# Output weights with a place for each block, gate weights loaded behind the last values, and the first up/gate products made in the merge stage

## Chip, cores and metric

One core of one Trainium2 chip. The metric is the device time of one execution of the kernel in microseconds (us); three runs are given by their median. The profile is one further execution, recorded by the hardware profiler.

## What is computed

One inference step of a hybrid decoder layer, on 256 prompt tokens and 32 sample tokens (8 sequences of 4). Two attention mixers (NSA and Fox) run side by side, are merged with sigmoid gates, and a feed-forward with a causal convolution follows. The parts that matter here:

```python
def merge_branches(x, o_cmp, o_sel, o_win, ng, o_fox, ga, gb, p):
    o_a = ng[..., 0:1] * o_cmp + ng[..., 1:2] * o_sel + ng[..., 2:3] * o_win
    ya = jnp.einsum('bte,ed->btd', o_a.reshape(B, T, D_QA), p['w_o_a'])
    yb = jnp.einsum('bte,ed->btd', o_fox.reshape(B, T, D_FOX), p['w_o_b'])
    return x + jnp.einsum('bte,ed->btd', ga * ya + gb * yb, p['w_out'])

def conv_ffn(h, prev_rows, p):
    hn = rms_norm(h, p['norm_ffn_g'])
    u = jnp.einsum('btd,df->btf', hn, p['w_up'])
    g = jnp.einsum('btd,df->btf', hn, p['w_gate'])
    ue = jnp.concatenate([prev_rows.astype(u.dtype), u], axis=1)
    uc = p['conv_b'] + sum(p['conv_w'][k] * ue[:, k:k + T] for k in range(CONV_W))
    y = jnp.einsum('btf,fd->btd', jax.nn.gelu(uc) * g, p['w_down'])
```

`ga` and `gb` are sigmoids of columns of the input projection. The model width D is 1024, the feed-forward width FF is 3072, all data are float32.

## The kernel before

The kernel is a row of stages (tokens, project, heads, prompt, compress, NSA decode, Fox decode, merge, feed-forward), each a block in which every engine has its own written-out order of instructions, tied together by semaphores; between two stages all engines meet at a barrier. P is 128, KD is 8 (blocks of the model width), NTOK is 288 (256 prompt and 32 sample columns).

**Products in three parts.** `product` (lines 222 to 229) multiplies two operands of which each is held as a high and a low half of type float32r (fp32r): high by high (L227), the first operand's high by the second's low (L228) and its low by the second's high (L229). `split_high` (L215) is a ScalarE copy that rounds to the high half, `split_low` (L220) a VectorE subtraction that gives the low half. In the gate, up/gate and w_o products the weights are the stationary operand and the tokens the moving one, so that a product has as many columns as tokens (288). In the out and down products the tokens are stationary and 512 weight columns move. Plain float32 products need no split.

**End of Fox decode** (`stage_fox_decode`). Keys and values of the past come as tiles of 1 MB each, gathered by GpSimd's queue into a ring of eight; the order is written out (`fox_order`), and `slot` gives the ring place and the semaphore value of a tile. TensorE makes logits, turns, and value products (`values`, L1589), each waiting for its tile on `ring_in`. SP waits for all logits (`qk`) and then issues the first block of the merge's gate columns and of w_o (`load_gates`, L1744; `load_wo`, L1750). ScalarE's last work is the high half of those gate weights. VectorE makes their low half and, behind it in its order, scales the rows out of the second half (L1733), which TensorE turns (L1599) and VectorE adds up (L1737).

**Merge** (`stage_merge`). Eight steps n, one block of 128 output columns each: 2 x 8 gate products and 2 x 4 w_o products on TensorE, sigmoid on ScalarE, multiplication and sum on VectorE. Weights have two slots; SP loads a slot when VectorE has made the low halves of what it held (`w_low`). Behind the steps come the out products: eight blocks k of w_out (512 KB each), each split into halves that lie in places that the gate and w_o weights have left (`wt_free` says after how many merge sums). The blocks arrive in R = 4 row tiles `wt[k % R]`; block k >= 4 waits for `wt_done`, a count of pairs of blocks with whose sample products TensorE is done:

```python
for k in range(KD):
    if k >= R:
        sp.wait_ge(wt_done, (k - R) // 2 + 1)
    sp.dma_start(wt[k % R][:, :], d["w_out"][0, k * P:(k + 1) * P, :]).then_inc(wt_in[k % R], 16)
```

TensorE makes token tile 0 over all k, both halves n of the columns (`out_products(0, n, k)`), and after each odd k the sample products of a pair (L1906, plain float32). After k = 5 it turns the conv taps and the conv state (L1911, L1913), which SP loads in front of the last four blocks. Then it makes tile 1: n = 0, then n = 1, eight k each, and between them the fold of the sample sums (after (0,3), L1922), the turns of the normed tile 0 (after (1,3), L1890) and of the sample rows (after (1,6)). Each `tile_done` lets VectorE add x and square (`add`), ScalarE take the root, VectorE norm (`norm`); TensorE turns the normed rows, ScalarE and VectorE split them into `hTh` and `hTl`. The last turns are those of tile 1 (g = 2, 3); nothing else is left for TensorE by then. Before the norms ScalarE and VectorE also split the first up/gate block (`ffn.ugh[0]`, `ffn.ugl[0]`).

**Feed-forward** (`stage_ffn`). 24 steps n of 128 hidden columns. TensorE makes 24 up and 24 gate products (8 k, three parts each, 288 columns), then down products of the step before (L2179 for the samples). The weights arrive as pairs of steps (`load_up_gate`, `load_down`); the halves of step n + 1 are split (ScalarE, then VectorE) while TensorE makes step n. Step n = 0 finds its weights split in merge; step n = 1 finds them in the same slot, unsplit.

## Time and profile before

| | us |
|---|---|
| median of three runs (lowest, highest) | 1044.89 (1043.42, 1046.19) |
| the profiled execution's own time | 1050.69 |
| its span | 1048.6 |
| TensorE busy (matmuls) | 879.1 (84%) |
| VectorE busy | 538.8 (51%) |
| ScalarE busy | 355.4 (34%) |
| GpSimd busy | 143.7 (14%) |

The span runs from the first to the last recorded instruction. The profiled execution is one execution, and its own time lies above the median of the three runs; durations are taken from it, and differences are set against its own time. A duration of a TensorE matmul holds its drain, so that matmuls overlap: the distance of two starts is what one costs. A plain float32 product shows as more than one record. Merge runs from 674 to 800 us, the feed-forward from 801 to the end.

### The profile page before, as it was taken

How to read it: one execution, taken by the hardware profiler on the slowest of the kernel's cores; microseconds unless marked ns; L12 is line 12 of the kernel's file. 1: busy time of each engine (PE TensorE's matmuls, PEld its weight loads, DVE VectorE, ACT ScalarE, POOL GpSimd, SP SyncE). 2: the span in 40 equal slices, each digit the busy share in tenths (PEclk: the TensorE clock that was granted, in tenths of full speed). 3: DMA queues.
4: the chain of work that ended last, by engine and by line, in shares of the span. 5: the costliest groups of instructions: out<-in, count | busy, mean ns of one | idle time of the engine just before them, and what ended most of it. 6: DMA issues, size and time to landing. Idle time of an engine off the chain costs nothing. (4 is left out here: it accounts for less than half of the span.)

```text
span 1048.6 us, 18213 instructions
## 1 busy us (share of the span) xinstructions
PE 879.1 (84%) x7327; PEld 728.6 (69%) x7327; DVE 538.8 (51%) x950; ACT 355.4 (34%) x605; POOL 143.7 (14%) x221
## 2 busy tenths in 40 slices
PE   2899358989999955556888986699997999999997
PEld 1888156879889843435666542399956898898885
DVE  5443658743433747374446240355555665665654
ACT  3231545443423312022234120244324444434431
POOL 0000300010220111412122433000000110111010
PEclk9999769999999976778899998899998999999999
DMA  5341583036422286545887999697524534635511
GB/s 193 120 159 56 157 233 119 1 114 150 161 83 82 113 299 241 222 161 200 315 320 286 369 426 417 236 235 210 177 81 139 179 125 159 202 120 173 187 40 53
DMA packets 95962, 191.68 MB, mean 183 GB/s; under 512 B 7418, under 2 KB 74778, under 8 KB 83514
## 3 DMA queue, kind: packets, MB, share of 16 engines
q1 hardware_dynamic: 80060, 87.45, 27.4%
q0 software_dynamic: 14544, 102.90, 25.3%
q8 instruction: 46, 0.75, 0.3%
q10 hardware_dynamic: 1296, 0.45, 0.2%
q14 instruction: 16, 0.13, 0.0%
HBM read 187.30 MB, written 7.64 MB: 186 GB/s over the span
## 5 line engine op out<-in xcount | busy, mean ns | idle before, releaser
L227 PE MATMUL banks<-tokens_turned_high,w_gates_high 128*128 128x288 f32 x320 | 96.2, 301 | 4.2 <-PEq L186 2.3
L229 PE MATMUL banks<-tokens_turned_high,w_gates_low 128*128 128x288 f32 x320 | 96.2, 301 | 0.0
L228 PE MATMUL banks<-tokens_turned_low,w_gates_high 128*128 128x288 f32 x320 | 94.9, 296 | 0.0
L958 PE MATMUL banks<-chunks_turned_high,cmp_w_high 64*128 64x256 f32 (+1 forms) x512 | 78.4, 298 | 5.3 <-DVE cmp_w_low L220 2.7
L1556 PE MATMUL banks<-consts_base,stream_rows 128*128 128x128 f32 x512 | 63.5, 287 | 14.9 <-DVE fox_keys_turned L1657 10.9
L958 PE MATMUL banks<-chunks_turned_low,cmp_w_high 64*128 64x256 f32 (+1 forms) x512 | 75.3, 285 | 0.0
L958 PE MATMUL banks<-chunks_turned_high,cmp_w_low 64*128 64x256 f32 (+1 forms) x512 | 75.1, 285 | 0.0
L1556 PEld LDWEIGHTS banks<-consts_base,stream_rows 128*128 128x128 f32 x512 | 60.4, 148 | 19.5 <-issue 19.5
L1669 ACT ACTIVATE fox_keys_turned<-banks 128x512 f32<-128x512 f32 x64 | 37.4, 597 | 96.6 <-PE banks L1633 58.7
L227 PEld LDWEIGHTS banks<-tokens_turned_high,w_gates_high 128*128 128x128 f32 x320 | 61.6, 193 | 5.2 <-issue 2.7
L228 PEld LDWEIGHTS banks<-tokens_turned_low,w_gates_high 128*128 128x128 f32 x320 | 62.3, 195 | 0.5
L220 DVE TENSOR_TENSOR chunks_turned_low<-banks,chunks_turned_high 128x512 fp32r<-128x512 f32 x64 | 41.1, 684 | 41.6 <-ACT chunks_turned_high L215 41.6
L229 PEld LDWEIGHTS banks<-tokens_turned_high,w_gates_low 128*128 128x128 f32 x320 | 61.4, 192 | 0.0
L958 PEld LDWEIGHTS banks<-chunks_turned_high,cmp_w_high 64*128 64x128 f32 x512 | 50.9, 190 | 12.9 <-issue 9.3
L215 ACT ACTIVATE chunks_turned_high<-banks 128x512 fp32r<-128x512 f32 x64 | 34.7, 596 | 72.7 <-PE banks L935 72.7
L227 PE MATMUL banks<-tokens_turned_high,w_up_gate_high 128*128 128x288 f32 x192 | 57.9, 302 | 0.0
L229 PE MATMUL banks<-tokens_turned_high,w_up_gate_low 128*128 128x288 f32 x192 | 56.9, 296 | 0.0
L228 PE MATMUL banks<-tokens_turned_low,w_up_gate_high 128*128 128x288 f32 x192 | 56.0, 292 | 0.0
L1589 PE MATMUL banks<-stream_rows,fox_probs_turned 128*32 128x512 f32 x256 | 42.1, 671 | 11.2 <-DMA stream_rows<-in_cache_fox_v,fox_row 11.2
L1657 DVE COPY fox_keys_turned<-banks 128x512 f32<-128x512 f32 x64 | 43.4, 689 | 15.1 <-PE banks L1556 14.8
L958 PEld LDWEIGHTS banks<-chunks_turned_high,cmp_w_low 64*128 64x128 f32 x512 | 51.1, 190 | 0.0
L958 PEld LDWEIGHTS banks<-chunks_turned_low,cmp_w_high 64*128 64x128 f32 x512 | 50.9, 190 | 0.0
(407 smaller groups left out, 2078.7 us busy)
## 6 DMA issues: line engine op xcount, KB each, us to landing
w_up_gate<-in_w_up SPq DMA_DIRECT2D x12, 1024.0 KB, 7.1
w_up_gate<-in_w_gate SPq DMA_DIRECT2D x12, 1024.0 KB, 9.7
w_down<-in_w_down SPq DMA_DIRECT2D x12, 1024.0 KB, 5.0
w_in_slot<-in_w_in SPq DMA_DIRECT2D x8, 1424.0 KB, 6.1
w_gates<-in_w_in SPq DMA_DIRECT2D x16, 512.0 KB, 5.4
w_out_rows<-in_w_out SPq DMA_DIRECT2D x8, 512.0 KB, 5.1
cmp_w<-in_cmp_w_k SPq DMA_DIRECT2D x4, 512.0 KB, 20.2
cmp_w<-in_cmp_w_v SPq DMA_DIRECT2D x4, 512.0 KB
```

The source lines that it names most:

```text
L215: return nc.scalar.activation(high, x, ACT.Copy)
L220: return nc.vector.tensor_tensor(low, x, high.bitcast(F32), ALU.subtract)
L227: nc.tensor.matmul(out, lh, rh, start=start, stop=False, **kw)
L228: nc.tensor.matmul(out, lh, rl, start=False, stop=False, **kw)
L229: return nc.tensor.matmul(out, ll, rh, start=False, stop=stop, **kw)
L958: ins = nc.tensor.matmul(c.ps[4 + g][:, 0:w], x[rows, half * CS + 4 * q + i, :], y[k % 2][rows, i, src], start=(q + i + half + part == 0), ...
L1556: ins = nc.tensor.transpose(c.ps[j][:, s * P:(s + 1) * P], ring[r][:, s, j * P:(j + 1) * P], c.k("ident"))
L1589: ins = nc.tensor.matmul(c.ps[6 - half][32 * b:32 * b + 32, :], pT[:, s * P + 32 * b:s * P + 32 * b + 32], v, start=(s == SLOTS), stop=(s ...
L1657: copy(kT[b][:, j, :], c.ps[j][:, :]).then_inc(fcopy[e], 1)
L1669: copy = lambda a, b: nc.scalar.activation(a, b, ACT.Copy)
```

## The change

Three edits.

1. In Fox decode SP waits for the last four value tiles of the ring before it issues the gate and w_o loads of the first merge block.
2. In merge each of the eight w_out blocks has a place of its own: four in `w_out_rows` as before, three in the rows of `h_normed`, the last one in the second w_o slot. Seven are issued one after the other; the eighth waits until the last merge weights are split. Up/gate of the first step follows, then the conv taps, the down weights, and, once two pairs of sample products are done, the conv state (now in the first three w_out places). TensorE turns taps and state within tile 1, after (0,5); VectorE copies them after the norms of tile 0 and the samples; TensorE waits for the copies in front of the first turns. ScalarE takes the roots of tile 0 and of the samples one after the other and splits behind both.
3. TensorE makes the 48 up/gate products of step n = 0 in merge, for 128 token columns in front of the last turns and for the other 160 behind them; the feed-forward skips them.

```diff
@@ stage_fox_decode, sync @@
             sp.wait_ge(qk, 2 * K4)
+            for b in range(B4):
+                r, there = slot(1, 1, K4 - 1, b)
+                sp.wait_ge(ring_in[r], there)
             load_gates(c, sp, c.gates, c.gates_in, 0)
@@ stage_merge, places @@
-        wt = [c.sb(f"w_out_rows{r}", [P, D], ctx=ctx) for r in range(R)]
+        w_out = c.sb("w_out_rows", [P, R, D], ctx=ctx)
-        taps_rows = hs[0:4 * FT, 0:P]
+        taps_rows = c.wo[0:4 * FT, :, :, :].rearrange("p a j e -> p (a j e)")[:, 512:512 + P]
-        st_rows = hn[0:2 * DB, :, :].rearrange("p t e -> p (t e)")
+        wt = [w_out[:, r, :] for r in range(R)] + [hn[:, t, :] for t in range(3)] + [wo[1][:, :, :, :].rearrange("p a j e -> p (a j e)")]
+        st_rows = w_out[0:2 * DB, 0:3, :].rearrange("p r e -> p (r e)")
@@ stage_merge, sync @@
-                if k >= R:
-                    sp.wait_ge(wt_done, (k - R) // 2 + 1)
-                sp.dma_start(wt[k % R][:, :], d["w_out"][0, k * P:(k + 1) * P, :]).then_inc(wt_in[k % R], 16)
-                if k == R - 1:
-                    sp.wait_ge(w_low, 2 * KD - 2)
-                    sp.dma_start(taps_rows[0:3 * FT, :], d["conv_w"][0].rearrange("w (f p) -> (w f) p", p=P)).then_inc(conv_in, 16)
-                    sp.dma_start(taps_rows[3 * FT:4 * FT, :], d["conv_b"][0].rearrange("(f p) -> f p", p=P)).then_inc(conv_in, 16)
-                    sp.dma_start(st_rows, d["state_ffn_conv"][0].rearrange("b w f -> (b w) f")).then_inc(conv_in, 16)
-                    ffn.load_up_gate(sp, 0, 0)
-                    ffn.load_down(sp, 0, 0)
+                if k == KD - 1:
+                    sp.wait_ge(w_low, 2 * KD)
+                sp.dma_start(wt[k], d["w_out"][0, k * P:(k + 1) * P, :]).then_inc(wt_in[k], 16)
+            ffn.load_up_gate(sp, 0, 0)
+            sp.dma_start(taps_rows[0:3 * FT, :], d["conv_w"][0].rearrange("w (f p) -> (w f) p", p=P)).then_inc(conv_in, 16)
+            sp.dma_start(taps_rows[3 * FT:4 * FT, :], d["conv_b"][0].rearrange("(f p) -> f p", p=P)).then_inc(conv_in, 16)
+            ffn.load_down(sp, 0, 0)
+            sp.wait_ge(wt_done, 2)
+            sp.dma_start(st_rows, d["state_ffn_conv"][0].rearrange("b w f -> (b w) f")).then_inc(conv_in, 16)
@@ stage_merge, tensor @@
-                if k == 5:
-                    pe.wait_ge(conv_in, 48)
...
-                    ins.then_inc(conv_turned, 1)
             for n in range(2):
                 for k in range(KD):
                     ins = out_products(1, n, k)
+                    if (n, k) == (0, 5):
+                        pe.wait_ge(conv_in, 48)
...
+                        turn.then_inc(conv_turned, 1)
                     if (n, k) == (0, 3):
                         pe.wait_ge(hs_ready, 1)
-                        pe.wait_ge(ffn.taps_ready, 2)
...
                     if (n, k) == (1, 3):
                         pe.wait_ge(hn_ready, 1)
+                        pe.wait_ge(ffn.taps_ready, 2)
...
+            def first_products(tok):
+                for x in range(2):
+                    for k in range(KD):
+                        ins = product(nc, c.ps[x][:, tok], (ffn.ugh[0][:, x, k, :], ffn.ugl[0][:, x, k, :]), (hTh[:, k, tok], hTl[:, k, tok]),
+                                      start=(k == 0), stop=(k == KD - 1))
+                    if tok.stop == NTOK:
+                        ins.then_inc((ffn.u_sum, ffn.g_sum)[x], 1)
+
+            pe.wait_ge(ffn.ug_low, 1)
+            pe.wait_ge(hcopy, 2)
+            first_products(slice(0, P))
             for g in range(2, 4):
                 pe.wait_ge(hn_ready, g + 1)
-                pe.wait_ge(hcopy, g - 1)
                 turn_h(g)
+            pe.wait_ge(hcopy, 6)
+            first_products(slice(P, NTOK))
@@ stage_merge, scalar @@
-            for i, t in enumerate((0, 2, 1)):
-                act.wait_ge(sq, i + 1)
...
+            for tiles in ((0, 2), (1,)):
+                for t in tiles:
+                    act.wait_ge(sq, (0, 2, 1).index(t) + 1)
+                    nc.scalar.activation(ss[0:rows[t], t:t + 1], ss[0:rows[t], t:t + 1], ACT.Sqrt, bias=c.eps[0:rows[t], :]).then_inc(root, 1)
+                for t in tiles:
+                    for g in range(2 * t, 2 * t + 2):
+                        act.wait_ge(hturn, turn_order.index(g) + 1)
+                        split_high(nc, turned_h(hTh, g), h_bank(g)).then_inc(hhigh, 1)
@@ stage_merge, vector @@
-            dve.wait_ge(conv_turned, 1)
-            nc.vector.tensor_copy(ffn.taps[:, :], c.ps[5][:, 0:4 * FT]).then_inc(ffn.taps_ready, 1)
-            nc.vector.tensor_copy(ffn.st[:, :, :], c.ps[6][:, 0:2 * DB * FT].rearrange("p (f s) -> p f s", f=FT)).then_inc(ffn.taps_ready, 1)
             dve.wait_ge(ffn.ug_high, 1)
...
                 norm(t, whole)
+            dve.wait_ge(conv_turned, 1)
+            nc.vector.tensor_copy(ffn.taps[:, :], c.ps[5][:, 0:4 * FT]).then_inc(ffn.taps_ready, 1)
+            nc.vector.tensor_copy(ffn.st[:, :, :], c.ps[5][:, 4 * FT:4 * FT + 2 * DB * FT].rearrange("p (f s) -> p f s", f=FT)).then_inc(ffn.taps_ready, 1)
             dve.wait_ge(tile_done, 2)
@@ stage_ffn, tensor @@
                         n = 4 * i + 2 * u + f
+                        if first(i) and n == 0:
+                            continue
                         pe.wait_ge(ug_low, n + 1)
```

## Rows read from the trace of the kernel before

**Rows 1.** Windows: length, busy time of each engine, granted clock, DMA share, GB/s.

```profile
640.00:655.00 15.00, 9.62 (x36) 2.12 (x34) 0.00 (x0) 0.00 (x0) 5.28 (x6) 0.76 1.03 416
655.00:674.00 19.00, 12.00 (x62) 4.09 (x62) 3.84 (x6) 1.91 (x1) 0.00 (x0) 0.83 0.59 231
...
690.00:755.80 65.80, 65.80 (x499) 65.80 (x498) 38.64 (x52) 28.71 (x38) 0.00 (x0) 1.00 0.76 209
...
792.60:801.20 8.60, 2.03 (x9) 1.57 (x8) 5.91 (x13) 1.49 (x3) 0.00 (x0) 0.62 0.00 0
801.20:809.30 8.10, 8.05 (x49) 8.08 (x49) 4.68 (x5) 4.85 (x6) 0.88 (x6) 0.77 0.89 288
809.30:1034.00 224.70, 224.70 (x1480) 200.54 (x1479) 132.11 (x187) 93.67 (x139) 25.40 (x68) 1.00 0.43 144
```

**Rows 2.** Timeline, end of Fox decode: start, duration, engine, instruction, idle time before it.

```profile
623.31 1.01 SPq L1744 DMA_DIRECT2D w_gates<-in_w_in  x2
...
666.42 3.62 PE L1589 MATMUL banks<-stream_rows,fox_probs_turned 128*32 128x512 f32 x26 [1.73 <-DMA stream_rows<-in_cache_fox_v,fox_row]
666.59 1.91 ACT L215 ACTIVATE w_gates_high<-w_gates 128x2048 fp32r<-128x2048 f32 x1 [35.18 <-DMA w_gates<-in_w_in]
668.61 2.29 DVE L220 TENSOR_TENSOR w_gates_low<-w_gates,w_gates_high 128x2048 fp32r<-128x2048 f32 x1 [36.10 <-ACT w_gates_high L215]
670.81 0.74 DVE L1733 SCALAR_TENSOR_TENSOR fox_rows_out<-banks,fox_sum,consts_fox 128x512 f32<-128x512 f32 x1
```

**Rows 3.** Instructions on the tile w_gates: landing times of its loads.

```profile
DMA to landing us min/median/max: 3.9/5.4/42.8
```

**Rows 4.** Timeline, end of the merge steps and out products of token tile 0.

```profile
728.21 2.06 SPq L1834 DMA_DIRECT2D w_out_rows<-in_w_out  x4
...
758.69 1.06 PE L1906 MATMUL banks<-w_out_rows,merged_sample 128*32 128x512 f32 x8
...
763.56 1.06 ACT L215 ACTIVATE w_gates_high<-w_out_rows 128x1024 fp32r<-128x1024 f32 x1 [5.99 <-DMA w_out_rows<-in_w_out]
...
766.02 0.47 PE L227 MATMUL banks<-w_gates_high,merged_high 128*128 128x512 f32 x1 [2.30 <-DVE w_gates_low L220]
...
771.71 1.65 PE L1913 MATMUL banks<-consts_base,h_normed 16*128 16x16 f32 x24
```

**Rows 5.** Timeline, out products of token tile 1 to the second up/gate step.

```profile
783.54 0.39 PE L227 MATMUL banks<-branch_out_high,merged_high 128*128 128x512 f32 x1
783.76 0.39 PE L228 MATMUL banks<-branch_out_low,merged_high 128*128 128x512 f32 x1
...
787.67 0.60 PE L1890 MATMUL banks<-consts_base,h_normed 128*128 128x128 f32 x4
...
796.98 1.97 PE L1890 MATMUL banks<-consts_base,h_normed 128*128 128x128 f32 x8 [4.32 <-DVE h_normed L2034]
...
799.62 0.69 DVE L220 TENSOR_TENSOR tokens_turned_low<-banks,tokens_turned_high 128x512 fp32r<-128x512 f32 x1 [0.16 <-ACT tokens_turned_high L215]
...
801.25 0.58 PE L227 MATMUL banks<-tokens_turned_high,w_gates_high 128*128 128x288 f32 x1 [2.30 <-PEq L186]
...
803.25 2.29 DVE L220 TENSOR_TENSOR w_up_gate_low<-w_up_gate,w_up_gate_high 128x2048 fp32r<-128x2048 f32 x1 [2.94 <-ACT w_up_gate_high L215]
...
809.30 0.30 PE L227 MATMUL banks<-tokens_turned_high,w_up_gate_high 128*128 128x288 f32 x1
809.43 0.29 PE L228 MATMUL banks<-tokens_turned_low,w_up_gate_high 128*128 128x288 f32 x1
```

**Rows 6.** Lines by form: a turn and a float32 product of one loop.

```profile
L689 PE MATMUL banks<-z,prompt_probs_turned 128*128 128x128 f32 x144 | 22.0, 292 | 0.0
...
L677 PE MATMUL banks<-consts_base,prompt_logits 128*128 128x128 f32 x72 | 13.6, 299 | 7.1 <-ACT prompt_logits L701 6.9
```

**Rows 7.** Timeline: float32 products of 128 columns; fp32r products of 256.

```profile
172.48 0.61 PE L666 MATMUL banks<-nsa_k_turned,nsa_q_prompt 128*128 128x128 f32 x4
...
260.06 0.28 PE L958 MATMUL banks<-chunks_turned_high,cmp_w_high 64*128 64x256 f32 x2
```

More of the change, by code:

```diff
@@ L1797, in stage_merge @@
         conv_in, conv_turned = c.sem("conv_rows_in"), c.sem("conv_rows_turned")
-        wt_in, x_in, gain_in = [c.sem(f"w_out_in{r}") for r in range(R)], c.sem("x_again_in"), c.sem("ffn_gain_in")
+        wt_in, x_in, gain_in = [c.sem(f"w_out_in{k}") for k in range(KD)], c.sem("x_again_in"), c.sem("ffn_gain_in")
         turned, o_high, o_low = c.sem("prompt_out_turned"), c.sem("branch_out_high_ready"), c.sem("branch_out_low_ready")
@@ L1905, in _ @@
                         kk, n = k - 1 + q // 2, q % 2
-                        ins = nc.tensor.matmul(c.ps[4][NS * q:NS * q + NS, :], ms[:, kk, :], wt[kk % R][:, n * 512:(n + 1) * 512],
+                        ins = nc.tensor.matmul(c.ps[4][NS * q:NS * q + NS, :], ms[:, kk, :], wt[kk][:, n * 512:(n + 1) * 512],
                                                start=(k == 1), stop=(k == KD - 1))
                     ins.then_inc(wt_done, 1)
-                if k == 5:
-                    pe.wait_ge(conv_in, 48)
-                    nc.tensor.transpose(c.ps[5][:, 0:4 * FT], taps_rows, c.k("ident")[0:4 * FT, 0:4 * FT])
-                    for f in range(FT):
-                        ins = nc.tensor.transpose(c.ps[6][:, f * 2 * DB:(f + 1) * 2 * DB], st_rows[:, f * P:(f + 1) * P], c.k("ident")[0:2 * DB, 0:2 * DB])
-                    ins.then_inc(conv_turned, 1)
             for n in range(2):
@@ L1917, in _ @@
                     ins = out_products(1, n, k)
+                    if (n, k) == (0, 5):
+                        pe.wait_ge(conv_in, 48)
+                        nc.tensor.transpose(c.ps[5][:, 0:4 * FT], taps_rows, c.k("ident")[0:4 * FT, 0:4 * FT])
+                        for f in range(FT):
+                            turn = nc.tensor.transpose(c.ps[5][:, 4 * FT + f * 2 * DB:4 * FT + (f + 1) * 2 * DB], st_rows[:, f * P:(f + 1) * P], c.k("ident")[0:2 * DB, 0:2 * DB])
+                        turn.then_inc(conv_turned, 1)
                     if (n, k) == (0, 3):
                         pe.wait_ge(hs_ready, 1)
-                        pe.wait_ge(ffn.taps_ready, 2)
                         for x in range(2):
@@ L1966, in _ @@
             for k in range(KD):
-                act.wait_ge(wt_in[k % R], 16 * (k // R + 1))
+                act.wait_ge(wt_in[k], 16)
                 act.wait_ge(w_low, 2 * KD)
                 act.wait_ge(sums, wt_free[k])
-                split_high(nc, wth[k], wt[k % R][:, :]).then_inc(wt_high, 1)
+                split_high(nc, wth[k], wt[k]).then_inc(wt_high, 1)
                 if k == R - 1:
@@ L1974, in _ @@
             split_high(nc, ffn.ugh[0][:, :, :, :], ffn.w_ug[0][:, :, :, 0:P]).then_inc(ffn.ug_high, 1)
-            for i, t in enumerate((0, 2, 1)):
-                act.wait_ge(sq, i + 1)
-                nc.scalar.activation(ss[0:rows[t], t:t + 1], ss[0:rows[t], t:t + 1], ACT.Sqrt, bias=c.eps[0:rows[t], :]).then_inc(root, 1)
-                for g in range(2 * t, 2 * t + 2):
-                    act.wait_ge(hturn, turn_order.index(g) + 1)
-                    split_high(nc, turned_h(hTh, g), h_bank(g)).then_inc(hhigh, 1)
+            for tiles in ((0, 2), (1,)):
[6 more added lines that the diff above has]
+                        split_high(nc, turned_h(hTh, g), h_bank(g)).then_inc(hhigh, 1)
         @block.vector
@@ L2186, in body @@
                         n = 4 * i + 2 * u + f
+                        if first(i) and n == 0:
+                            continue
                         pe.wait_ge(ug_low, n + 1)
                         for x, (s, free) in enumerate(((u_sum, ue_out), (g_sum, hid_ready))):
-                            if not first(i) or n:
-                                pe.wait_ge(free, n)
+                            pe.wait_ge(free, n)
                             for k in range(KD):
@@ L2194, in body @@
                             ins.then_inc(s, 1)
-                        if first(i) and n == 0:
-                            continue
                         pe.wait_ge(hid_low, n)
```

5 lines of the change are left out of this document (3 added, 2 removed).

## The prediction, made before the changed kernel had run

> **What bounds the kernel now.** I first read the windows view over the three places that the change touches [rows 1]. From 809.30 us to 1034.00 TensorE is busy for all of 224.70 us, and from 690 to 755.80 it is too; there only TensorE's work counts, and whatever shifts the start of either stretch shifts the end. The gaps lie between: 655 to 674 (12.00 of 19 us busy), 792.60 to 801.20 (2.03 of 8.60, at a mean granted clock of 0.62), and a wait of 2.30 us ahead of 766.02 [rows 4]. So I treat each edit as moving one of three starts: the merge stage (674.0), the first product of the second up/gate block (809.30), and what lies between.
>
> Then the timeline of the Fox stage's end [rows 2]. SP issues the first gate columns at 623.31; they land only with the last values, at 666.6, since the value tiles fill the DMA engines. TensorE starts its last run of value products at 666.42 (3.62 us, to 670.04). VectorE makes the low half of the gate weights from 668.61 to 670.90 and, behind it in program order, the rows out at 670.81. Both chains end together. In the merge stage the timeline [rows 4] shows the out products waiting for weights: the split at 763.56 sat 5.99 us behind a load, TensorE 2.30 us behind that. Behind the products [rows 5] the chain is: last sum, VectorE's norm of the second token tile, its turn at 796.98 (4.32 us idle), low split to 800.31, stage change to 801.25, first up/gate products to 809.30, while ScalarE and VectorE split the second block's weights beside them (to 805.54).
>
> **Part 1, gate weights behind the last values.** Removed: 1.57 MB (two 512 KB gate and two 256 KB w_o transfers) beside the values. With the DMA queues saturated at 416 GB/s [rows 1], the values end 1.57/0.42 = 3.7 us earlier, at 662.7, and the last value products at 666.3. Added: SP now waits for the four last value tiles and only then issues. Nothing but the w_o loads is queued behind it. From issue to landing a gate load takes 3.9 us at best, 5.4 in the median [rows 3]; with half a microsecond for the second issue the pair lands at 662.7 + 0.5 + 5.4 = 668.6 instead of 666.6. ScalarE's split (1.91), VectorE's (2.29) and the rows out are in program order behind it, so the lead on the values is not used and the stage ends 2.0 us later. The cover that used to hide the load, the value stream, is what is taken away. Bounds: 0 with 3.9 us and a lead of 4.5; +4 if the pair takes 7.8 us, twice the best single load. I take **+2.0**. The w_o loads land some 2 us behind, ahead of their split, which the next stage makes behind its first turns.
>
> **Part 2, every w_out block in its own place.** Seven blocks are issued behind the last merge loads (728) and the eighth behind the last merge split (744); all are there before ScalarE is free for block 4 at 757.6 (763.56 less its 5.99 of waiting). SP's queue now has up/gate behind block 7 and lands it near 755; its split comes at 761.6. So ScalarE splits blocks 4 to 7 at about 1.0 us each to 761.6, VectorE at 1.24 each to 763.5, and TensorE, at 763.65 behind blocks 0 to 3, never waits. A pair of blocks took 3.9 us there (12 products at 0.23 us, sample products 1.06 [rows 4, 5]). Blocks 4 to 7 end at 763.65 + 7.8 = 771.45, against 777.29: -5.8. The turns of the conv rows (1.65 us, 1.85 with the taps') are in that difference; they come back in tile 1, between (0,5) and (0,6). Their rows are loaded last, behind the second pair of blocks (763.7), and land by 769, ahead of their use at 777.7; at nothing, covered by tile 1's products. Tile 1 without its waits is 14.7 us in the rows that I summed (36 products of 0.23 in three runs with the fold's 1.9 between them, turns 0.8, nine, sample turns 0.6, three), so its last sum is at 771.45 + 14.7 + 1.85 = 788.1, against 792.66: **-4.5**.
>
> **Part 3, VectorE's order.** The taps' copies (0.26 and 0.55 us) now stand behind both norms, and ScalarE takes both roots ahead of the splits, so the sample rows' norm no longer sits behind a split. VectorE is free at 782.6, before TensorE asks for the taps at 783.8. It is then on time for the last sum: add, square, root, norm as before [rows 5], first half normed at 791.1, all at 791.75; the turn could start at 791.1, against 796.98: -5.9.
>
> **Part 4, first up/gate products in two pieces.** Removed from the next stage: 48 products of 288 columns, 0.133 us each [rows 5], 6.4 at full clock; they took 8.05 at the clock of 0.77 that the idle gap left. Added: 48 of 128 columns ahead of the last turns and 48 of 160 behind them. No row shows an fp32r product of fewer than 256 columns. The narrowest [rows 7] have 256, and last 0.28 us each against the 0.30 of 288 columns. Two ends:
> By columns alone a product costs no less than its weight load. The 24 turns with 128 weight columns and 16 moving took 1.65 us, 0.067 each with the last one's drain off [rows 4]; that gives 0.067 and, with 160 columns, 0.08: 3.2 + 3.85 = 7.05 us.
> As a plain f32 product of the same shape: 144 records for 72 products (the turns beside them, which the same loops count, leave 72) [rows 6], two records each, 0.112 a record (four in 0.61, less 0.28 for the last one's drain, over three) [rows 7], so 0.224; by columns 0.277 at 160: 10.75 + 13.3 = 24.05 us.
> I take the upper end. The nearest row in shape is this one, 128x128 with 4-byte operands, and the one-pass price stands in the trace at 256 columns and above alone; every product narrower than that has the two-record price.
> Then: first piece 788.2 to 798.95, past the norm that it was to cover (ready at 791.75); turns to 799.85; last split at 801.3 (1.4 us behind them, as before); second piece to 814.6; stage change 0.95, to 815.5. Now the second block's weights have no cover: 1.91 on ScalarE and 2.29 on VectorE with their handovers, 4.4 us, to 819.9. TensorE has by then idled 5.3 us, and a gap of that kind left the clock low for 1.7 us' worth of work before; I add it: 821.6 against 809.30, **+12.3** for parts 2 to 4 together. Later steps are TensorE's alone [rows 1], and the loads of the second slot, now issued at 815.5, land in the 9 us before they are split (some 825, due at 830).
>
> **Sum.** +2.0 + 12.3 = +14.3 us on the profiled span of 1048.6. The profiled execution took 1050.69 us, 5.8 above the median of 1044.89; taken to the median, 1044.89 + 14.3 = **1059.2**. Below, faster and slower mean by over 0.3%, 3.1 us, about what a measurement of this kernel can tell from no change.
>
> **Rivals.**
> *The narrow products go by columns* (not slower). Place: the two pieces in merge; price 7.05 instead of 24.05. The first piece then ends at 791.4, ahead of the norm; turns to 792.4; split at 793.8; second piece to 797.7; second block at 803.0, 804.7 with the clock. That is -4.6, with part 1 -2.6: 1042.3. With part 1 at 0 it is 1040.3, faster. The two cases part at 9.75 us for both pieces, 0.10 us a product: below that the change gains. For it: columns set the price at 256, 288 and 512 alike. Against: no narrow row. Chance 0.28, of which 0.11 faster.
> The Trainium skill, TensorE: Matmul & The Clock Gate, Back-to-back issue gap, gives about 81 ns a matmul for a stream of weight loads and matmuls of 128 columns. It would put the time near this rival's, some 1 us later (an estimate from that figure); no row here shows such a product in fp32r.
> *One record at two cycles a column*, as the 128-column turns have (four in 0.60 us, 0.107 apart [rows 5]; taken at 0.112). 5.4 + 6.7 us: second block at 808.0, 809.7 with the clock; +0.4 + 2.0: 1047.3. Chance 0.10, same or just slower.
> *The change doesn't do what it says*: up/gate or a w_out block lands late behind SP's new waits, and the -4.5 of part 2 is not had; on my main case 1063 to 1064. Speaking against it: 13 us between issue and use. Chance 0.04.
>
> **Numbers.** Main case 0.58: its own range is 1055 to 1064, from part 1's bounds (-2, +2) and 0.21 to 0.24 us a product. Range 1042 to 1063.5: it reaches to the column rival's time and leaves out its faster half. Faster 0.12 (0.11 of the column rival, 0.01 else), same 0.22 (0.16 of it, 0.06 of the middle case), slower 0.66.
>
> **What would show it.** In the changed trace: gate loads issued near 663 and landing 5 to 6 us later; rows out near 673, the merge stage at 676. No idle in front of the out products; last sum of tile 1 4.5 us earlier against the merge stage's start. In merge, 48 products of 128x128 with starts 0.22 us apart and 48 of 128x160 with 0.28; at 0.07 and 0.08 my forecast is wrong and the rival's is right. At the feed-forward's start TensorE idle for 5 us behind the split of the second block, the granted clock below 1 behind it.

## The result, and the profile after

The changed kernel takes 1055.59 us in the median of 15 runs (1052.59 to 1058.19); the kernel before, run beside it on the same chips, takes 1047.62 (1042.22 to 1053.70). The ratio is 1.0075 with a 95% interval of [1.0055, 1.0095]: slower by 7.9 us. On the median of 1044.89 that is 1052.7, within the range of 1042 to 1063.5, below the main case's own 1055 to 1064. The direction was forecast; the size was +14.3 and is +7.9.

The profiled executions hide this: their spans are 1048.6 us before and 1048.2 after. The two kernels are the same up to the end of Fox decode, and there the traces already differ. VectorE's last copy of Fox logits starts at 623.32 us in the trace of before and at 615.33 in that of after; in the traces of the experiments, with the same code up to there, it starts anywhere from 615.7 to 624.9. This scatter comes ahead of the change, so I set every trace against this instant. Merge starts with SP's first gate load of the stage; its steps end where VectorE begins the low half of the last merged block.

| us behind the last Fox logits | merge starts | merge steps end | VectorE begins the last sum of tile 1 | first product of the second up/gate block | end of span |
|---|---|---|---|---|---|
| before | 50.70 | 134.28 | 170.69 | 185.98 | 425.28 |
| after | 53.69 | 138.44 | 169.39 | 192.09 | 432.87 |

The end lies 7.6 us later, as the timed ratio has it. Of this 3.0 is there when merge starts and 4.2 when its steps end; up to the last sum 5.5 are gained; from there to the second block 7.4 are lost, and behind it 1.5.

The first view is the windows of the changed kernel (columns as in [rows 1]), over the places that the prediction named.

```profile
640.00:655.10 15.10, 8.31 (x48) 2.26 (x39) 0.00 (x0) 0.00 (x0) 3.76 (x4) 1.00 0.89 368
655.10:669.00 13.90, 4.73 (x30) 2.10 (x30) 3.83 (x6) 1.91 (x1) 0.00 (x0) 0.81 0.45 113
669.00:677.20 8.20, 6.72 (x29) 6.36 (x30) 4.39 (x7) 3.73 (x7) 1.84 (x3) 0.50 0.96 260
784.90:790.30 5.40, 5.40 (x51) 5.40 (x51) 2.94 (x7) 0.30 (x1) 0.00 (x0) 1.00 0.00 0
790.30:792.30 2.00, 0.59 (x6) 0.35 (x4) 1.18 (x2) 1.09 (x2) 0.00 (x0) 1.00 0.00 0
792.30:793.40 1.10, 0.94 (x8) 0.94 (x9) 0.11 (x1) 0.00 (x0) 0.00 (x0) 1.00 0.00 0
793.50:801.90 8.40, 8.40 (x41) 8.40 (x40) 0.00 (x0) 0.00 (x0) 0.00 (x0) 0.50 0.00 0
802.00:807.40 5.40, 0.11 (x1) 0.00 (x0) 2.32 (x2) 4.32 (x5) 2.29 (x5) 0.50 0.62 188
807.40:810.50 3.10, 3.08 (x13) 3.08 (x14) 2.95 (x6) 0.68 (x3) 0.38 (x3) 0.50 1.11 354
810.50:1034.00 223.50, 223.50 (x1469) 199.21 (x1468) 131.21 (x184) 93.43 (x138) 26.95 (x68) 1.00 0.44 146
```

What to see: three stretches at a granted clock of 0.50 (1.2 of 2.4 GHz). One opens the merge stage. One lies in the second piece of the narrow products, where TensorE is busy for 8.40 of 8.40 us. One opens the second block, behind 5.3 us in which TensorE does nothing. From 810.50 on TensorE is busy throughout, as before [rows 1]: what is late at the second block stays late.

The timeline around the end of Fox decode answers to [rows 2].

```profile
655.12 3.62 PE L1592 MATMUL banks<-stream_rows,fox_probs_turned 128*32 128x512 f32 x26 [1.40 <-DMA stream_rows<-in_cache_fox_v,fox_row]
655.16 1.01 SPq L1747 DMA_DIRECT2D w_gates<-in_w_in  x2
...
661.13 1.91 ACT L215 ACTIVATE w_gates_high<-w_gates 128x2048 fp32r<-128x2048 f32 x1 [37.71 <-DMA w_gates<-in_w_in]
663.14 2.29 DVE L220 TENSOR_TENSOR w_gates_low<-w_gates,w_gates_high 128x2048 fp32r<-128x2048 f32 x1 [39.31 <-ACT w_gates_high L215]
665.35 0.74 DVE L1736 SCALAR_TENSOR_TENSOR fox_rows_out<-banks,fox_sum,consts_fox 128x512 f32<-128x512 f32 x1
...
666.15 1.11 PE L1602 MATMUL banks<-consts_base,fox_rows_out 128*128 128x128 f32 x4 [7.41 <-DVE fox_rows_out L1736]
...
669.06 3.65 PE L1858 MATMUL banks<-consts_base,h_rows 128*128 128x128 f32 x16 [1.80 <-PEq L186]
```

SP issues the gate loads as the last value tiles land (655.16), and ScalarE can split 5.97 us later. The last values come 39.79 us behind the last Fox logits instead of 43.10, a lead of 3.3; the split starts 2.5 later than before. TensorE, done with the values at 658.74, idles 7.41 us, makes the rows' four turns in 1.11 us and the 16 turns of the merge stage in 3.65.

The timeline of ScalarE and VectorE behind the merge steps answers to the waits in [rows 4].

```profile
753.65 1.04 ACT L215 ACTIVATE w_gates_high<-h_normed 128x1024 fp32r<-128x1024 f32 x1
754.59 1.04 ACT L215 ACTIVATE w_o_high<-h_normed 128x1024 fp32r<-128x1024 f32 x1
...
754.72 1.23 DVE L220 TENSOR_TENSOR w_gates_low<-h_normed,w_gates_high 128x1024 fp32r<-128x1024 f32 x1 [0.52 <-ACT w_gates_high L215]
```

Blocks 4 and 5 are split right behind the merge steps, with no wait for a load, and no TensorE instruction of the out products shows idle time.

The timeline from the last sum on, which answers to [rows 5], with the narrow products:

```profile
784.72 0.69 DVE L2043 TENSOR_TENSOR h_rows<-banks,h_rows 128x512 f32<-128x512 f32 x1 [0.29 <-PE banks L229]
...
785.13 0.27 PE L227 MATMUL banks<-tokens_turned_high,w_gates_high 128*128 128x128 f32 x1
785.25 0.27 PE L228 MATMUL banks<-tokens_turned_low,w_gates_high 128*128 128x128 f32 x1
785.36 0.28 PE L229 MATMUL banks<-tokens_turned_high,w_gates_low 128*128 128x128 f32 x1
...
789.82 1.06 PE L1893 MATMUL banks<-consts_base,h_normed 128*128 128x128 f32 x8
...
792.46 0.34 PE L227 MATMUL banks<-tokens_turned_high,w_gates_high 128*128 128x160 f32 x1 [1.57 <-DVE tokens_turned_low L220]
...
793.59 0.42 PE L227 MATMUL banks<-tokens_turned_high,w_gates_high 128*128 128x160 f32 x1
793.80 0.41 PE L228 MATMUL banks<-tokens_turned_low,w_gates_high 128*128 128x160 f32 x1
...
803.06 1.91 ACT L215 ACTIVATE w_up_gate_high<-w_up_gate 128x2048 fp32r<-128x2048 f32 x1 [11.48 <-PEq L186]
...
805.08 2.29 DVE L220 TENSOR_TENSOR w_up_gate_low<-w_up_gate,w_up_gate_high 128x2048 fp32r<-128x2048 f32 x1 [12.67 <-ACT w_up_gate_high L215]
...
807.42 0.61 PE L227 MATMUL banks<-tokens_turned_high,w_up_gate_high 128*128 128x288 f32 x1 [5.31 <-DVE w_up_gate_low L220]
```

A narrow product is one record, and the next starts 0.11 us behind it, with 128 columns and with 160; at half clock 0.21. That is neither of my two prices; the middle case had it for 128 columns, and put 0.14 for 160. The split of the second block stands alone, as forecast: TensorE waits 5.31 us.

### The profile page after: what moved, and what is told of

The parts are those of the page before. It is cut to its first block and busy times, and to the rows that moved or that the text cites. A ratio compares the mean times of both kernels' runs of the same rounds, so it can differ in the third digit from the quotient of the medians.

```text
span 1048.2 us, 18310 instructions
## 1 busy us (share of the span) xinstructions
PE 879.4 (84%) x7375; PEld 731.4 (70%) x7375; DVE 538.2 (51%) x950; ACT 355.1 (34%) x605; POOL 146.9 (14%) x221
## 5 line engine op out<-in xcount | busy, mean ns | idle before, releaser
L227 PE MATMUL banks<-tokens_turned_high,w_gates_high 128*128 128x288 f32 (+2 forms) x336 | 101.3, 302 | 3.0 <-DVE tokens_turned_low L220 1.6
L229 PE MATMUL banks<-tokens_turned_high,w_gates_low 128*128 128x288 f32 (+2 forms) x336 | 101.4, 302 | 0.0
L228 PE MATMUL banks<-tokens_turned_low,w_gates_high 128*128 128x288 f32 (+2 forms) x336 | 99.9, 297 | 0.0
L227 PEld LDWEIGHTS banks<-tokens_turned_high,w_gates_high 128*128 128x128 f32 x336 | 65.8, 196 | 4.1 <-DVE branch_out_low L220 1.8
L228 PEld LDWEIGHTS banks<-tokens_turned_low,w_gates_high 128*128 128x128 f32 x336 | 66.6, 198 | 0.5
L229 PEld LDWEIGHTS banks<-tokens_turned_high,w_gates_low 128*128 128x128 f32 x336 | 65.6, 195 | 0.0
L1592 PE MATMUL banks<-stream_rows,fox_probs_turned 128*32 128x512 f32 x256 | 40.1, 634 | 10.6 <-DMA stream_rows<-in_cache_fox_v,fox_row 10.6
```

The source lines that it names most:

```text
L227: nc.tensor.matmul(out, lh, rh, start=start, stop=False, **kw)
L228: nc.tensor.matmul(out, lh, rl, start=False, stop=False, **kw)
L229: return nc.tensor.matmul(out, ll, rh, start=False, stop=stop, **kw)
L1592: ins = nc.tensor.matmul(c.ps[6 - half][32 * b:32 * b + 32, :], pT[:, s * P + 32 * b:s * P + 32 * b + 32], v, start=(s == SLOTS), stop=(s ...
```

## The experiments

Each is read in two ways: the ratio to the kernel before, from timed runs on one chip, and its trace set against the last Fox logits.

| us behind the last Fox logits | merge starts | merge steps end | last sum | second block | end | end, against before |
|---|---|---|---|---|---|---|
| e1 no value wait | 50.86 | 134.46 | 165.40 | 187.54 | 428.84 | +3.6 |
| e2 products in the feed-forward | 53.49 | 138.20 | 169.13 | 185.03 | 424.25 | -1.0 |
| e3 places and order | 52.18 | 135.20 | 166.15 | 181.93 | 421.15 | -4.1 |
| e4 value wait alone | 53.62 | 138.37 | 174.80 | 189.75 | 429.03 | +3.8 |
| e5 whole in merge | 50.65 | 134.68 | 165.61 | 186.46 | 428.00 | +2.7 |
| e6 first piece twice | 50.77 | 134.80 | 165.72 | 189.72 | 431.35 | +6.1 |
| e7 second piece of 288 | 50.52 | 134.54 | 165.47 | 185.14 | 427.16 | +1.9 |
| e8 second block split early | 52.04 | 135.06 | 166.01 | 185.44 | 428.64 | +3.4 |
| e9 value wait, rows first | 51.75 | 134.75 | 171.27 | 187.58 | 426.86 | +1.6 |
| e10 both repairs | 52.63 | 140.68 | 171.63 | 187.55 | 432.37 | +7.1 |
| e11 fillers | 50.68 | 134.71 | 165.66 | 179.43 | 418.64 | -6.6 |

### The parts one by one: e1, e2, e3, e4

e1 is the changed kernel without the wait for the values, e2 the changed kernel with the 48 products of the first block back in the feed-forward, e3 both of these (so the places and VectorE's order alone), e4 the kernel before with the wait alone. The edits of e1 and of e2:

```diff
-            for b in range(B4):
-                r, there = slot(1, 1, K4 - 1, b)
-                sp.wait_ge(ring_in[r], there)
```

```diff
-            pe.wait_ge(ffn.ug_low, 1)
-            pe.wait_ge(hcopy, 2)
-            first_products(slice(0, P))
             for g in range(2, 4):
                 pe.wait_ge(hn_ready, g + 1)
+                pe.wait_ge(hcopy, g - 1)
                 turn_h(g)
-            pe.wait_ge(hcopy, 6)
-            first_products(slice(P, NTOK))
```

Expected of e1:

> The changed kernel without part 1 (SP issues the gate loads behind the last logits, as before). Theory A, from the two traces set against the last copy of the logits (623.32 and 615.33 us): part 1 costs 4.2 us, 3.0 of it up to the merge stage and 1.2 in the merge stage's first products at the low clock; so +3.7 us (ratio 1.0035) against the kernel before. Rival B, part 1 costs the forecast 2.0 us and the narrow products the rest: +5.9 us (1.0057).

Expected of e2:

> The changed kernel without part 4 (all 48 first up/gate products in the feed-forward, 288 columns). Theory A: what parts 2 and 3 gain (5.5 us) less part 1 (4.2): -1.3 us (0.9988). Rival B (part 1 costs 2.0): -3.5 us (0.9967). If the products in merge are harmless: +7.9 us, as the change.

Expected of e3:

> Parts 2 and 3 alone (places for w_out, order of roots and taps). Theory A: 4.1 us at the last sum of token tile 1 and 1.4 behind it, -5.5 us (0.9947). Rival C, the gain at the out products is given back behind them: 0 to -2 us (0.998 to 1.000).

Expected of e4:

> The kernel before with part 1 alone. Theory A: +4.2 us (1.0040): gate loads issued 3.3 us earlier than the values ended before, landed 2.5 us later than before, merge stage 3.0 us later, its first products at the granted clock 0.50. Rival B: +2.0 us (1.0019), the merge's start not colder than before.

Measured: e1 1.0021 [0.9990, 1.0051], e2 0.9986 [0.9961, 1.0010], e3 0.9958 [0.9930, 0.9986], e4 1.0024 [0.9996, 1.0052]; by the traces +3.6, -1.0, -4.1 and +3.8 us. The three parts add up whichever way they are taken. The wait for the values costs 3.8 alone, 3.1 between e3 and e2 and 4.0 between e1 and after. The products in merge cost 8.6 between e2 and after and 7.7 between e3 and e1 (9.0 counted from merge's start, as e3's Fox decode ended 1.3 us late). The places and the order bring 4.1 (5.6 counted from merge's start). So the loss of 7.6 is 3.8, plus 8.6, less some 5. The timed runs bear this out in part. The interval of e3 lies below 1, and those of e1 and e2 lie below that of the changed kernel, so each of the two parts costs something in it. The intervals of e1, e2 and e4 against the kernel before all hold 1, so the sizes rest on one trace each, and in the table's traces without the wait merge's start alone scatters from 50.5 to 52.6 us. No run separates the places from the order.

The windows tell why the wait costs more than its load is late. First the last 8 us ahead of merge and the first 8 of it in the kernel before, then the same two stretches in e4.

```profile
666.00:674.00 8.00, 4.28 (x30) 1.80 (x30) 3.84 (x6) 1.91 (x1) 0.00 (x0) 1.00 0.04 12
674.02:682.02 8.00, 6.06 (x35) 5.85 (x36) 4.03 (x7) 3.51 (x8) 1.83 (x3) 0.79 0.91 265
```

```profile
665.84:673.84 8.00, 1.11 (x4) 0.71 (x4) 3.84 (x6) 1.91 (x1) 0.00 (x0) 0.67 0.15 37
...
673.84:681.84 8.00, 6.50 (x28) 6.12 (x29) 4.39 (x7) 3.89 (x8) 1.83 (x3) 0.50 0.93 261
```

In the kernel before TensorE's value products lie beside the splits, and merge starts at full clock and has 0.79 over 8 us. In e4 they end before the load has landed, TensorE has 1.11 us of work in 8 instead of 4.28, and the whole first 8 us of merge run at 0.50: 28 matmuls instead of 35.

### Is it the order of VectorE behind the wait? e9

The kernel before with the wait, and the low split of the gate weights behind the rows out:

```diff
-                if half:
-                    dve.wait_ge(c.merge_high, 1)
-                    split_low(nc, c.gates_low[:, :, :, :], c.gates[:, :, :, :], c.gates_high[:, :, :, :]).then_inc(c.merge_low, 1)
...
                 ins.then_inc(o_done, 1)
+            dve.wait_ge(c.merge_high, 1)
+            split_low(nc, c.gates_low[:, :, :, :], c.gates[:, :, :, :], c.gates_high[:, :, :, :]).then_inc(c.merge_low, 1)
```

> The kernel before with part 1 and VectorE's low split of the gate weights moved behind the rows out. Theory I (part 1 costs because the rows out stand behind the late split in VectorE's order): merge starts 2.5 us earlier than with part 1 alone, that is +0.2 to +0.5 us after the kernel before, end +1 (e4: merge +2.9, end +3.8). Rival J (the late landing itself sets the end of the stage, the order does not matter): as e4.

Measured 0.9989 [0.9973, 1.0006], by the trace +1.6 where e4 has +3.8. The rows out come at 46.22 us instead of 49.95, merge starts 1.05 later than before instead of 2.9, and its first 8 us have a clock of 0.82:

```profile
669.06 0.75 DVE L1733 SCALAR_TENSOR_TENSOR fox_rows_out<-banks,fox_sum,consts_fox 128x512 f32<-128x512 f32 x1 [36.43 <-PE banks L1592]
...
671.46 2.29 DVE L220 TENSOR_TENSOR w_gates_low<-w_gates,w_gates_high 128x2048 fp32r<-128x2048 f32 x1
```

When the merge steps end e9 is 0.5 us behind the kernel before, and e4 is 4.1; 1.0 of the 1.6 at e9's end arises behind the last sum, where its edit changes nothing. So by these traces more than half of the wait's price is what stood behind it on VectorE and the clock that this idle time left. The split itself begins later here than in e4 (46.68 against 45.73 us, with the last values 1 us later), and costs less all the same. The timed runs are less clear: the trace's +1.6 lies above e9's interval (-2.8 to +0.6 us), which doesn't part e9 from no change and overlaps that of e4. That the wait gains anything in this order isn't shown.

### How the narrow products are priced: e6, e12

e6 makes the first piece twice, 96 products of 128 columns instead of 48, in e1.

```diff
             first_products(slice(0, P))
+            first_products(slice(0, P))
```

> No part 1; the 48 products of 128 columns are made twice, so 96 in front of the last turns. By the 0.111 us a product read in the changed kernel: e1 plus 5.3 us, +8.9 against the kernel before. If the clock falls within the narrow stream by itself: 0.213 us for what comes behind the fall, up to 5 us more.

Measured 1.0057 [1.0033, 1.0082]. The windows of the first and second piece, and of the second block:

```profile
789.70:800.30 10.60, 10.60 (x97) 10.60 (x97) 3.09 (x7) 0.29 (x1) 0.00 (x0) 1.00 0.00 0
...
802.80:808.00 5.20, 5.20 (x47) 5.20 (x47) 0.00 (x0) 0.00 (x0) 0.00 (x0) 1.00 0.01 3
...
813.68:820.00 6.32, 6.32 (x30) 6.32 (x31) 3.73 (x8) 3.35 (x7) 0.34 (x2) 0.59 1.06 373
```

From the first start (789.47) to the last (800.02) 95 distances in 10.55 us are 0.111 us each: the doubled piece adds the 5.3 us that this price asks for. The end moved by 2.5 us only (+6.1 against e1's +3.6), for the second piece now kept its full clock. So narrow products don't always run at half clock.

e12 measures the price by shape, with groups of 40 products of changed size ahead of the last turns of e11.

```diff
+            def fill(n, w, m):
+                for _ in range(n):
+                    nc.tensor.matmul(c.ps[0][0:w, 0:m], mh[:, 0, 0:w], wth[0][:, 0:m], start=True, stop=True)
+            fill(40, P, 128)
...
+            fill(40, 64, 64)
```

> A measurement of the disputed price, in front of the last turns, with the extra products writing to a bank that nobody reads: groups of 40 fp32r products, in order 128 weight columns with 128, 64, 200 and 240 moving columns, then 64 weight columns with 128 and with 64 moving, each group set off by six products of 512 columns. It is extra work, so the total time says nothing; the distances of starts at full clock do. Theory W (the 128 weight columns set the price of a narrow product, some two cycles each): 0.111 us for 128, 64, 200 and 240 moving columns alike, and with 64 weight columns 0.055 to 0.06 us. Theory F (a fixed price per fp32r product): 0.111 us in all six groups. Theory C (moving columns, two cycles each, up to some width): 0.055 us with 64 moving columns and 128 weights, 0.111 with 64 weights and 128 moving, and more than 0.11 at 200. The half-clock price, should the clock fall in a group, is 1.9 to 2 times each of these.

The lines by form in four stretches, each within one group (durations in ns, then the first and the last start), 128 weight columns with 128, 64 and 240 moving ones, then 64 weight columns with 128:

```profile
L1944 PE MATMUL banks<-w_out_high,merged_high x29: 273/275/277, 783.8 to 786.9; 128*128 128x128 f32 x29
```

```profile
L1944 PE MATMUL banks<-w_out_high,merged_high x29: 276/277/278, 789.3 to 792.4; 128*128 128x64 f32 x29
```

```profile
L1944 PE MATMUL banks<-w_out_high,merged_high x29: 273/274/277, 802.8 to 805.9; 128*128 128x240 f32 x29
```

```profile
L1944 PE MATMUL banks<-w_out_high,merged_high x26: 221/223/225, 808.4 to 809.9; 128*64 128x128 f32 x26
```

28 distances in 3.1 us are 0.111 us, for 64, 128 and 240 moving columns alike (with 200, 24 distances in 2.7 us). With 64 weight columns 25 distances take 1.5 us: 0.060; the last group, 64 weight columns with 64 moving, has 0.058. So theory W holds: up to 240 moving columns the 128 weight columns set an fp32r product's price, and half of them half the price.

### Where the loss could be had back: e5, e7, e8, e10

All four start from e1. e5 makes the block's products in one piece of 288 columns behind the last turns; e7 makes the second piece with all 288 columns (the first is then extra); e8 splits the second block's weights in merge, behind the first ones, into a place of their own; e10 is e7 and e8 together. Their cores:

```diff
@@ e5 @@
-            first_products(slice(0, P))
-            first_products(slice(P, NTOK))
+            first_products(slice(0, NTOK))
@@ e7 @@
-            first_products(slice(P, NTOK))
+            first_products(slice(0, NTOK))
@@ e8, scalar; vector in the same way @@
+                if len(tiles) == 2:
+                    act.wait_ge(conv_turned, 1)
+                    split_high(nc, ffn.ugh[1][:, :, :, :], ffn.w_ug[0][:, :, :, P:2 * P]).then_inc(ffn.ug_high, 1)
```

Expected of e5:

> No part 1; the 48 first products stay in merge but in one piece of 288 columns behind the last turns. Against the kernel before, from the last copy of the logits to the end of the trace (e1 stands at +3.6 us, e3 at -4.1). Theory D (what costs is the uncovered split of the second block, 4.4 us, and a colder clock): about -1 us, second block's first product 3 us later than in e3. Rival E (what costs is the narrowness of the products): about -4, as e3.

Expected of e7:

> No part 1; the second piece makes all 288 columns again instead of 160. Theory F (the low clock behind the turns stays because the stream of narrow products does not lift it; wide ones do): 6.4 to 8.5 us for the second piece instead of 9.3 although it does more, +0.7 to +2.8 against the kernel before. Rival G (the clock falls by the gap alone and stays as long whatever runs): 48 times 0.24 us, 11.5, +5.8.

Expected of e8:

> No part 1; the second block's weights are split in merge too, behind the turns of the conv rows and the norm of token tile 1, in the room that the w_out rows have left. Theory D: the 4.4 us in front of the second block go, -0.8 us against the kernel before. Rival H (the split was not what the second block waited for, or its cost comes back on VectorE ahead of the last split): +2 to +4.

Expected of e10:

> No part 1, second block split in merge (as e8) and a second piece of 288 columns (as e7). Theory D alone: e7 (+1.9 us in its trace) less the 4.4 of the uncovered split and what the clock gives back: -2 to -3. Rival K (what the split gives is lost again to the low clock in the second block, as in e8): +1 to +3.

e5: 1.0034 [1.0007, 1.0062], +2.7 by the trace where -1 was expected. The idle wait ahead of the last turns is back, the first block's first 22 products ran at half clock, and so did the second block's start (808.46 to 813.2), behind a gap of 5.6 us. Neither theory had this. Without the cut into two pieces the loss by the trace is nearly e1's, so the cut alone isn't what costs.

e7: 1.0007 [0.9981, 1.0033], +1.9, within what theory F gave, though e6 speaks against its reason, since narrow products kept the full clock there. From its first start to its last the second piece took 6.3 us at full clock, against 8.7 in e1 with fewer columns; the second block then ran at half clock for 5.9 us. The windows show the piece, the gap and the block:

```profile
798.80:805.50 6.70, 5.97 (x46) 5.74 (x44) 0.00 (x0) 0.00 (x0) 0.00 (x0) 1.00 0.00 0
805.50:810.00 4.50, 0.00 (x0) 0.00 (x0) 2.27 (x2) 4.27 (x5) 2.23 (x4) 0.92 0.69 221
810.08:816.00 5.92, 5.92 (x24) 5.92 (x25) 3.42 (x8) 2.94 (x4) 0.35 (x2) 0.50 1.06 370
```

e8: 1.0013 [0.9987, 1.0039], +3.4, no better than e1 and as rival H had it. The gap did shrink, from 5.7 to 2.0 us, but the second piece ran at half clock, and so did the 24 products up to 810.2 behind the gap. TensorE also met a new wait, 1.25 us at 817.72, for the third block. The windows of second piece, gap and block:

```profile
792.80:802.40 9.60, 9.58 (x47) 9.59 (x48) 0.00 (x0) 0.00 (x0) 0.00 (x0) 0.53 0.00 0
802.40:804.50 2.10, 0.54 (x4) 0.35 (x3) 0.05 (x1) 0.62 (x3) 0.36 (x4) 0.50 0.00 0
804.50:810.20 5.70, 5.70 (x24) 5.70 (x25) 3.47 (x7) 2.95 (x4) 0.46 (x3) 0.50 0.92 301
```

e10: 1.0001 [0.9981, 1.0021]. Its trace has +7.1, of which 1.9 were there when merge started and 4.5 arose within the merge steps (one gate load landed late, and TensorE waited 3.06 us for its low half, in code that the edit doesn't touch), so only its end is read. From the last sum to the second block it takes 15.9 us, all of them at full clock; before has 15.3 and e1 22.1. Then the second slot is late:

```profile
821.74 0.40 PE L227 MATMUL banks<-tokens_turned_high,w_gates_high 128*128 128x288 f32 x1 [3.99 <-DVE w_gates_low L220]
```

```profile
817.45 1.91 ACT L215 ACTIVATE w_gates_high<-w_up_gate 128x2048 fp32r<-128x2048 f32 x1 [5.50 <-DMA w_up_gate<-in_w_gate]
```

TensorE waits 3.99 us for the third block's low half, ScalarE 5.50 us for its load, which is issued only when the feed-forward begins (807.74). The lead that products and splits in merge give is used up here.

### Without the idle clock: e11

e3 with TensorE kept busy by extra products that nobody reads, 12 ahead of the last turns and 9 behind them.

```diff
+            def fill(n):
+                for _ in range(n):
+                    nc.tensor.matmul(c.ps[0][:, :], mh[:, 0, 0:P], wth[0][:, 0:512], start=True, stop=True)
+
+            fill(12)
             for g in range(2, 4):
...
                 turn_h(g)
+            fill(9)
```

> Parts 2 and 3 alone (e3) with 12 filler products of 512 columns in front of the last turns and 9 behind them, into a bank that nobody reads; their work is extra and not part of the result. Theory L (the first block of the feed-forward starts at the low clock because TensorE idled around the last turns): first block at 0.133 us a product from its start, 2 us earlier than e3, -6 us against the kernel before. Rival M (the clock is low there whatever runs before, or the fillers hold up the turns): -3 to -4.

Measured 0.9924 [0.9905, 0.9944], 1040.82 us in the median: faster than both kernels, -6.6 us by the trace. The windows of the gap and of the first block, in e3 and then in e11:

```profile
791.00:793.60 2.60, 0.52 (x2) 0.55 (x3) 0.95 (x2) 0.93 (x2) 0.28 (x3) 0.50 0.00 0
793.60:801.60 8.00, 8.00 (x49) 8.00 (x48) 4.70 (x5) 4.33 (x6) 0.60 (x3) 0.74 0.98 323
```

```profile
790.50:792.50 2.00, 1.12 (x5) 0.57 (x3) 0.39 (x1) 0.00 (x0) 0.00 (x0) 1.00 0.00 0
792.50:799.00 6.50, 6.44 (x49) 6.47 (x50) 4.36 (x5) 4.87 (x6) 0.99 (x6) 1.00 0.86 272
```

From the first product of the first block to the first of the second it is 6.4 us, where e3 has 8.5 (793.08 to 801.58). Counted from merge's start the fillers bring 1.0 us over e3, since they also delay the first block by 1.1; the other 5.6 of the 6.6 are the places and the order. The intervals of e3 and e11 overlap, so this 1.0 rests on the traces, and fewer fillers ahead of the turns weren't tried.

## Why the prediction was right in direction and too high

**Part 1, +2.0 forecast, 3.0 at merge's start and 4.2 at the end of its steps; e4 3.8 alone.** The load was right: a lead of 3.3 us (3.7 forecast), 5.97 from issue to split (5.9), together +2.5. That the rows out wait behind the split in program order was right too, and by the trace of e9 this order is the larger part of the price. The term that failed is the one that wasn't there: the values end before the gates land, TensorE idles 7.41 us, and the rows' turns (+0.45) and the first 8 us of merge (+1.2) run at half clock. I had read the lead as unused, and not as idle time of TensorE.

**Parts 2 and 3, right.** Forecast was a last product of tile 1 that ends 4.5 us earlier, and turns that can start 5.9 earlier. In e3, which has these parts alone, the last product ends 113.9 us behind merge's start, where before has 118.6 (792.66 less 674.02): -4.7. The last turns start 117.0 behind it, where before has 123.0 (796.98): -6.0. The difference between the two I put down to part 3, which no run has alone: VectorE, 1.35 us late for the last sum before, was on time. In the changed kernel VectorE begins that sum 4.3 earlier against merge's start, with the 1.2 that merge's first steps had lost to the clock in it.

**Part 4 is where the size went wrong.** Parts 2 to 4 were forecast at +12.3, and e1, which has them alone, has +3.6. Since the last turns were to start 5.9 us earlier, the forecast has 18.2 for part 4 (12.3 and 5.9); measured are 8.6 (after against e2). The step that failed is the choice of the upper end, "as a plain f32 product of the same shape", 0.224 and 0.277 us. An fp32r product narrower than 256 columns stays one record and costs 0.111 us for either width. 24.05 us became 5.3 for the first piece and 9.4 for the second, 14.7 in all: 9.4 us less than the sum had. The nearest row in shape (128x128 of 4-byte operands) was the wrong neighbour, since it shows two records a product, and the narrow fp32r ones have one. My argument that every product under 256 columns has the two-record price mixed width with type: all of those are plain float32, and the sample products of L1906, plain float32 with 512 moving columns, have two records as well, eight for four products [rows 4]. The rows nearest in kind, fp32r of 256 and 288 columns, were a bound I had and set aside.

The rival by columns was wrong as well: 0.067 and 0.080 were forecast, and the price doesn't go with the moving columns (e12). The Trainium skill, TensorE: Matmul & The Clock Gate, Back-to-back issue gap, gives about 81 ns for a stream of weight loads and matmuls of 128 columns; this figure doesn't carry over to fp32r, where the trace has 111. The break-even of the rival's paragraph, 0.10 us a product, has part 1's 2.0 us in it; without them the same sum parts at 11.75 us for both pieces, 0.12 a product. So without the wait and at full clock the change should come out about even, which is an estimate, since no run has it. In e1's +3.6 us, 33 of the 48 products of the second piece at 0.21 instead of 0.11 make 3.3; in e6's +6.1, with all pieces at full clock, the doubled piece makes 5.3. That leaves 0.3 and 0.8.

The middle case had the price for 128 columns, 0.112 us, and a chance of 0.10. It gave +2.4 where +7.6 was measured: 2.2 are part 1's and 2.7 the second piece's, most of it at half clock (9.4 instead of 6.7; e6 has 5.3 at full clock); 0.3 are in no single term. So the direction was right in part by luck. With a price near the measured one my own sum has +2.4, which I would have called the same. What makes the change clearly slower is the half clock in the second piece, which no case of mine had, and a part 1 at the upper end of its bounds.

**The gap at the feed-forward's start** was right: 5.3 us of idle TensorE forecast, 5.31 seen; then 1.5 us lost to the clock against 1.7. That this clock would be low already in the pieces, with TensorE busy throughout, was no part of any case.

**The markers named ahead.** Issue, landing (5 to 6 us behind it) and the out products without idle came as said; the starts 0.22 and 0.28 us apart didn't, and neither did 0.07 and 0.08.

**What stays open.** Why the clock falls in the second piece in after, e1 and e8, and not in e6, e7 and e10. From the first of the eight turns to the piece's first product it is 2.6 us in all six, and the work before and in it is the same kind. In after, e1 and e8 the clock fell 0.5 to 1.6 us behind the piece's first start, so that the idle time just ahead may have a share in it. Longer or wider pieces kept the clock in three of three traces and the original ones lost it in three of three. Each was profiled once, but the mean granted clock of all their runs speaks against chance: its median is 0.935 to 0.936 in e6, e7 and e10, and 0.928 to 0.930 in after, e1 and e8. From the second piece on e6 and e7 have 6.8 us at half clock in their traces, and after and e1 have 17.1; the 10 us between them make 0.005 of the mean. Whether the second slot's load could be issued early enough for e10 to gain wasn't tried.

## What to carry to other kernels

When work is cut into narrower pieces, price the pieces by what both operands ask for: here 96 products of 0.11 us did the work of 48 of 0.133, so that 4.2 us more of TensorE's time (10.6 against 6.4) were paid to cover 3.0 us of its waiting (ahead of the last turns in e3; in the kernel before it was 4.3, of which the places and the order had already taken 1.3). A product moved ahead also stops covering what lay beside it, so ask first whose cover it was: the second block's split stood alone for 5.3 us. And before a wait is put in front of a load, count what stands behind the consumer on each engine, and what TensorE does in the meantime: the load was 2.5 us late, and the slower turns and merge steps behind the idle time made 4.2 of it.

## What the runs showed of the hardware that was not expected

- An fp32r product with 128 weight columns costs 0.111 us at full clock for 64, 128, 200 and 240 moving columns (e12) and for 160 (after, e6), against 0.133 for 288 and 0.23 for 512; at half clock it costs 0.21 with 160 moving columns (after). With 64 weight columns it costs 0.060 (e12).
- The granted clock can fall while TensorE is busy without a break. In e12 it fell behind the group with 64 moving columns, with no idle time in the 13 us before (0.56 in the second row below). In the changed kernel it fell in the second piece, 1 us behind its start and so close behind idle time, but then stayed at 0.50 for 8.4 us of 8.4 busy.

```profile
789.50:792.50 3.00, 3.00 (x29) 3.00 (x29) 0.00 (x0) 0.00 (x0) 0.00 (x0) 1.00 0.00 0
793.40:795.20 1.80, 1.80 (x7) 1.41 (x7) 0.00 (x0) 0.00 (x0) 0.00 (x0) 0.56 0.03 9
```

- Products that nobody reads paid for themselves, by the traces of e3 and e11: 21 of them, in stretches where TensorE would mostly have waited, kept the clock at 1.00 through the 48 products behind, for a net 1.0 us.
